# Experts' scatter as a one-hot matmul in fp32r with the rows in two parts, mixing weights applied per slot

### What is the reference?

```python
def moe_swiglu(x, router, wg, wu, wd):
    xt = x.reshape(b * t, d)
    logits = (xt @ router).astype(F32)
    top_val, top_idx = lax.top_k(logits, TOP_K)
    top_w = jax.nn.softmax(top_val, axis=-1)
    combine = jnp.einsum('nk,nke->ne', top_w, jax.nn.one_hot(top_idx, N_EXPERTS, dtype=F32)).astype(x.dtype)
    out = jnp.zeros_like(xt)
    for e in range(N_EXPERTS):
        out = out + combine[:, e:e + 1] * swiglu(xt, wg[e], wu[e], wd[e])
    return out.reshape(b, t, d)
```

### What was edited?

The mixing weights leave the one-hot. The transposed matrix now has only zeros and ones and is held in fp32r; the output rows are held as a high and a low part in fp32r, and each scatter is two matmuls. The weight of each slot comes from two one-column matmuls (the gather's one-hot by the column of the tokens' weights) and is applied as the rows leave PSUM, by ScalarE for the high part and by VectorE for the low part. The one-hot that is transposed is the gather's own, so a separate one isn't made any more, and the next expert's one-hot waits until the transposes are done. The bank of the rows is now set free by VectorE.

```diff
-        YROW = view(bigB, 3072, D)
         GM = view(bigA, 0, 2, P)
-        SM = view(bigA, 256, 2, P)
-        SMT = view(bigA, 512, 2, P)
+        WTOK = view(bigA, 256, 2, 1)
...
+        SMT, YH, YL = over("SMT", "bigA", 512, [P, 2, P]), over("YH", "bigB", 3072, [P, D]), over("YL", "hT", 2048, [P, D])
...
                 def scatter(i, b, n):
                     o, full = bank_ready(b, n)
                     t, c = i // 2, i % 2
-                    pe.matmul(o[:, :], SMT[:, t, :], YROW[:, 512 * c:512 * (c + 1)], start=True, stop=True).then_inc(full, 1)
+                    pe.matmul(o[:, :], SMT[:, t, :], YH[:, 512 * c:512 * (c + 1)], start=True, stop=False)
+                    pe.matmul(o[:, :], SMT[:, t, :], YL[:, 512 * c:512 * (c + 1)], start=False, stop=True).then_inc(full, 1)
...
                             for t in range(2):
-                                mm = pe.transpose(o[:, t * P:(t + 1) * P], SM[:, t, :], ident)
+                                pe.transpose(o[:, t * P:(t + 1) * P], GM[:, t, :], ident)
+                            for t in range(2):
+                                mm = pe.matmul(o[:, 2 * P:2 * P + 1], GM[:, t, :], WTOK[:, t, :], start=t == 0, stop=t == 1)
                             mm.then_inc(full, 1)
...
-                            act.activation(SMT[:, :, :], bank[b][:, 0:2 * P].rearrange("p (t s) -> p t s", t=2), ACT.Copy)\
-                                .then_inc(bank_free[b], 1)
+                            act.activation(SMT[:, :, :], bank[b][:, 0:2 * P].rearrange("p (t s) -> p t s", t=2), ACT.Copy)
+                            act.activation(WSLOT[:, :], bank[b][:, 2 * P:2 * P + 1], ACT.Copy).then_inc(bank_free[b], 1)
...
                         if (m, j) == ("d", NJ - 1):
                             b, n = moe_at(p, e, "Y", c)
                             act.wait_ge(bank_full[b], n + 1)
-                            act.activation(YROW[:, 512 * c:512 * (c + 1)], bank[b][:, :], ACT.Copy).then_inc(bank_free[b], 1)
+                            if c == 0:
+                                bs, ns = moe_at(p, e, "ST")
+                                act.wait_ge(bank_free[bs], ns + 1)
+                            act.activation(YH[:, 512 * c:512 * (c + 1)], bank[b][:, :], ACT.Identity, scale=WSLOT[:, :])\
+                                .then_inc(sem("rows_rounded"), 1)
...
                             if j == 2:
-                                one_hot(SM, e, COMB).then_inc(sem("scatter_ready"), 1)
+                                dve.tensor_copy(WTOK[:, :, :], COMB[:, :, bass.ds(e, 1)]).then_inc(sem("scatter_ready"), 1)
                             if j == 4:
+                                b, n = moe_at(p, e, "ST")
+                                dve.wait_ge(bank_full[b], n + 1)
                                 one_hot(GM, e + 1, SELM).then_inc(sem("gather_ready"), 1)
...
+                        if (m, j) == ("d", NJ - 1):
+                            b, n = moe_at(p, e, "Y", c)
+                            dve.wait_ge(sem("rows_rounded"), e * 2 + (p * NE * 2 + c + 1))
+                            cols = slice(512 * c, 512 * (c + 1))
+                            dve.scalar_tensor_tensor(out=YL[:, cols], in0=bank[b][:, :], scalar=WSLOT[:, :],
+                                                     in1=YH[:, cols].bitcast(F32), op0=ALU.mult, op1=ALU.subtract).then_inc(bank_free[b], 1)
```

More of the change, by code:

```diff
@@ L422, in build @@
         RT = tiny(64).rearrange("p (k e) -> p k e", k=8)
-        MX, IDXF = tiny(8), tiny(4)
+        MX, IDXF, WSLOT = tiny(8), tiny(4), tiny(1)
         wts = tiny(4)
@@ L2052, in scattered @@
                     dve.tensor_tensor(y, bank[b][:, :], y, ALU.add).then_inc(bank_free[b], 1)
-                dve.memset(YROW[:, :], 0.0)
-                dve.memset(SMT[:, :, :], 0.0).then_inc(sem("moe_cleared"), 1)
+                dve.memset(YH[:, :].bitcast(F32), 0.0)
+                dve.memset(YL[:, :].bitcast(F32), 0.0)
+                dve.memset(SMT[:, :, :].bitcast(F32), 0.0).then_inc(sem("moe_cleared"), 1)
                 one_hot(GM, 0, SELM).then_inc(sem("gather_ready"), 1)
```

### What did one profiled run look like?

How to read it: one execution, slowest core, us unless ns; L and a number is a source line. 1 busy time by engine, 2 the same in 40 slices (tenths; PEclk the granted TensorE clock), 3 DMA queues, 4 the chain that set the end, 5 groups by cost and what they waited for, 6 DMA issues and landing times.

```text
span 2319.4 us, 28339 instructions
## 1 busy us (share of the span) xinstructions
PE 2209.3 (95%) x10512; PEld 1753.3 (76%) x10512; DVE 1460.7 (63%) x1636; ACT 1211.2 (52%) x1254; POOL 54.0 (2%) x105
## 2 busy tenths in 40 slices
PE   4998999989999999999898899999999999999998
PEld 2795666768888888797466787888888887878886
DVE  1436445453343333646355788888888888888887
ACT  2342444242322322433254577777777777777775
POOL 4000000000000000000000000000000000000000
PEclk9998889999999999999799899999999999999999
DMA  9224333223223222122442699999999999999994
GB/s 298 76 94 151 121 110 110 73 92 108 90 90 109 90 87 67 40 87 66 177 146 73 218 362 334 365 337 354 349 345 366 334 371 324 363 337 365 339 346 181
DMA packets 247204, 483.87 MB, mean 209 GB/s; under 512 B 8544, under 2 KB 21488, under 8 KB 247008
## 3 DMA queue, kind: packets, MB, share of 16 engines
q1 hardware_dynamic: 245056, 478.84, 58.4%
q0 software_dynamic: 1392, 1.99, 0.4%
q10 hardware_dynamic: 688, 2.15, 0.3%
HBM read 481.90 MB, written 1.05 MB: 208 GB/s over the span
## 4 chain that ended last, share of the span: by engine, by line
PE 87%; DVE 6%; ACT 3%; issue 2%; DMA 2%; SPq 1%; POOL 0%; DVEq 0%; ACTq 0%; POOLq 0%
PE bank L823 23%; PE bank L825 23%; PE bank L824 23%; PE bank L1015 3%; PE bank L998 2%; DMA ring<-in_mod_w 2%; PE bank L986 1%; PE bank L847 1%; PE bank L858 1%; PE bank L1141 1%; PE bank L839 1%; SPq L702 1%; PE bank L988 1%; PE bank L1169 1%; PE bank L983 1%
## 5 line engine op out<-in xcount | busy, mean ns | idle before, releaser
L595 DVE TENSOR_TENSOR W2L<-ring,W2H 128x2048 fp32r<-128x2048 f32 x126 | 288.6, 2290 | 119.8 <-ACT W2H L590 119.8
L595 DVE TENSOR_TENSOR W0L<-ring,W0H 128x2048 fp32r<-128x2048 f32 x126 | 288.7, 2291 | 112.1 <-ACT W0H L590 112.1
L595 DVE TENSOR_TENSOR W1L<-ring,W1H 128x2048 fp32r<-128x2048 f32 x126 | 288.3, 2288 | 95.3 <-ACT W1H L590 95.3
L590 ACT ACTIVATE W2H<-ring 128x2048 fp32r<-128x2048 f32 x126 | 241.7, 1918 | 160.4 <-PE bank L825 154.1
L590 ACT ACTIVATE W1H<-ring 128x2048 fp32r<-128x2048 f32 x126 | 241.7, 1918 | 121.9 <-PE bank L825 121.9
L590 ACT ACTIVATE W0H<-ring 128x2048 fp32r<-128x2048 f32 x126 | 241.7, 1918 | 52.2 <-PE bank L825 52.0
L823 PE MATMUL bank<-W1H,TH 128*128 128x512 f32 x560 | 222.4, 397 | 7.4 <-DVE TL L2068 7.4
L823 PE MATMUL bank<-W2H,TH 128*128 128x512 f32 x560 | 225.1, 402 | 0.0
L825 PE MATMUL bank<-W2H,TL 128*128 128x512 f32 x560 | 218.3, 390 | 0.0
L825 PE MATMUL bank<-W1H,TL 128*128 128x512 f32 x560 | 218.2, 390 | 0.0
L824 PE MATMUL bank<-W2L,TH 128*128 128x512 f32 x560 | 218.2, 390 | 0.0
(11 more groups left out here) (335 smaller groups left out, 3991.9 us busy)
## 6 DMA issues: line engine op xcount, KB each, us to landing
ring<-in_moe_wg SPq DMA_DIRECT2D x112, 1024.0 KB, 6.7
ring<-in_moe_wu SPq DMA_DIRECT2D x112, 1024.0 KB, 6.9
ring<-in_moe_wd SPq DMA_DIRECT2D x112, 1024.0 KB, 6.9
ring<-in_mod_w SPq DMA_DIRECT2D x48, 1024.0 KB, 7.7
ring<-in_ffn_wg SPq DMA_DIRECT2D x14, 1024.0 KB, 5.0
ring<-in_ffn_wu SPq DMA_DIRECT2D x14, 1024.0 KB, 5.0
ring<-in_ffn_wd SPq DMA_DIRECT2D x14, 1024.0 KB, 5.0
ring<-in_w_in SPq DMA_DIRECT2D x16, 768.0 KB, 4.3
```

Of the source, the lines that this page charges most:

```text
L590: act.activation(hi, raw, ACT.Copy).then_inc(split_hi, 1)
L595: dve.tensor_tensor(lo, raw, hi.bitcast(F32), ALU.subtract).then_inc(split_lo, 1)
```

### How fast was the old version?

| what | value |
|---|---|
| time, median of 3 runs | 2321.68 us (2318.31 to 2326.02) |
| the profiled execution's own time | 2321.62 us |
| its span in the profile | 2319.4 us |
| TensorE busy | 2209.3 us, 95% |
| VectorE busy | 1460.7 us, 63% |
| ScalarE busy | 1211.2 us, 52% |
| stretch of 126 us, one expert (1424 to 1550): TensorE, VectorE, ScalarE busy | 125.07, 108.78, 93.88 us |
| the same stretch: granted clock, DMA share, GB/s | 1.00, 0.97, 349 |
| chain that ended last: share of TensorE | 87% |
| scatter matmuls in the expert stage (two records for each) | 72 records, 592 ns mean |

### What happened to the run time?

New time over old: 0.9961, so close to no change.

The changed kernel takes 2311.86 us (median of 6 runs, 2309.10 to 2314.21) against 2320.78 us for the kernel before on the same chip. The ratio is 0.9961 with a 95% interval of 0.9945 to 0.9978, so it is faster by 0.39%. The two profiled executions have spans of 2319.4 and 2312.1 us, 7.3 us apart.

A forecast was written before the change was run, and what follows sets the result against it. The prediction took TensorE to bound the expert stage, about 126 us for each of eight experts. Scatters -12.5, one-column matmuls +4 and the new wait +3 gave -5.5 us, so 2316 us, range 2309 to 2323.

The forecast's parts named there:

- A change within 0.3%: Whole kernel: time within 0.3% of the kernel before, chance 0.56; faster by over 0.3% had 0.38, slower 0.06.
- A plain fp32 scatter holds TensorE for 0.85 us, two fp32r matmuls for 0.46, so each of 32 saves 0.39 us.: TensorE, expert stage: each scatter drops from 0.85 to 0.46 us; the 32 inside the loop save 12.5 us.
- The two one-column matmuls per expert cost 0.5 us.: TensorE, each expert: two added one-column fp32 matmuls, four weight loads, cost 0.5 us, 4 us in all.
- Some 0.36 us per expert turn into a wait behind the second scatter: TensorE after the first two scatters: it comes 0.78 us earlier, ScalarE doesn't move; 0.36 us per expert lost, some 3 us.
- VectorE's passes for the low part fit in: VectorE: two passes of 0.68 us each; one fits idle time, the other delays the split perhaps 0.25 us, unnoticed by TensorE.
- Nothing is gained at the very end.: Last scatters: wait about 0.9 us more, run in 2.8 instead of 3.67 us, then VectorE's additions set the pace.
- The strongest way to the other side: Where experts meet: no slack on ScalarE and VectorE, each next split 1.4 us late, TensorE waits; about 2328 us; slower 0.06.

### Why was the prediction right, and where its terms were off?

The change made the kernel faster because TensorE is the engine that sets the pace of the expert stage and its time in the scatters was halved. With the scatters back in plain fp32 and everything else of the change kept, the kernel took 2324.3 us instead of 2311.86, and an expert 126.59 us instead of 125.38; the kernel before has 126.14. The forecast was 2316 us with a range of 2309 to 2323; it took the right path and came out 4 us too high. It had 5.5 us of gain, where the medians have 8.9 and the profiled executions 7.3. A change within 0.3% was called likeliest. The measured one is 0.39% with an interval of 0.22% to 0.55%, so which side of 0.3% it is on isn't settled.

Two lines of the kernel before are needed for the first step: the first scatter, and the tile after the next, which starts twelve matmuls later (start us, duration us).

```profile
1427.67 1.02 PE L1141 MATMUL bank<-bigB,bigA 128*128 128x512 f32 x2
...
1431.30 0.39 PE L823 MATMUL bank<-W0H,TH 128*128 128x512 f32 x1
```

- *A plain fp32 scatter holds TensorE for 0.85 us, two fp32r matmuls for 0.46, so each of 32 saves 0.39 us.* Direction and mechanism were right, the size was too small. It was read from the start of the scatter to the second matmul behind it. From the scatter at 1427.67 to the tile at 1431.30 are 3.63 us, less the twelve matmuls of 0.227 us between: 0.91 us. The matmuls behind an fp32 one start slightly further apart for a while, and that was left out. In the changed kernel the same stretch is 3.17 us, so 0.45 us. Each scatter saves about 0.45 us, the 32 in the loop 14.4 us and not 12.5. The Trainium skill, "FP8 and Floating Point Precision", section "TensorE Precision Notes", says that true FP32 is done in four passes through the array; the trace agrees, as 0.91 us is four times 0.227 us.
- *The two one-column matmuls per expert cost 0.5 us.* Right: without them an expert took 124.94 us instead of 125.38, so 0.44 us, 3.5 us in all, and the kernel 2309.05 us.
- *Some 0.36 us per expert turn into a wait behind the second scatter, some 3 us in all, because ScalarE's chain with its table load doesn't move.* Right in place and cause, too small in size. In the changed kernel ScalarE has two table loads of 1.28 us, one after the other with a rounding between, in each of the first seven experts and none in the last; the forecast named only the one ahead of the silu. An expert of the seven took 125.48 us, the last one 124.82; with ScalarE's loop over the experts written out, which leaves no load where experts meet, each took 124.82. So the wait is worth 0.65 us in each of seven experts, 4.6 us in all. The forecast counted only the late start, which is 0.42 us in the trace. Besides, the first matmul of the late tile was followed by the next after 0.34 us instead of 0.23, and the tile before it lost 0.08 us in the same way, which makes 0.61. In the kernel before, the same edit left an expert at 126.14 us: TensorE came to that tile late enough.
- *VectorE's passes for the low part fit in; the second pushes a split by 0.25 us, which TensorE doesn't notice.* Right. They took 0.745 us each instead of 0.68. Against the scatter's start, which moved by 1.29 us, the split moved by 1.05, so it came 0.24 us later, ended at 1426.10 and was needed at 1426.83. ScalarE's pass rose from 0.598 to 0.690 us; it now takes a scale per partition, and its function is Identity in place of Copy, two things that no run separates. The Trainium skill, "ScalarE: Activation LUTs", section "What ACT_TABLE_LOAD costs", gives about 93 ns for an operand with one value per partition and 1283 ns for the load; the trace agrees with both, with 92 ns and 1283 ns. The same section has 2.66 us for every switch to a different set, a drain counted in. The trace differs: the instruction ahead of the load at 1427.16 had ended at 1427.14, and the next one starts at 1428.45, so the load holds ScalarE for 1.29 us. That the set was a different one isn't shown by the trace.
- *Nothing is gained at the very end.* Wrong by 0.7 us. The stretch behind the last gather went from 22.65 to 21.92 us. From ScalarE's last copy of rows to the end of the last addition it is 5.09 us before and 4.79 after, since the eight matmuls of the last scatters start within 1.7 us and VectorE's four additions run back to back; and the gap after the additions is 0.43 us shorter, which no run explains.
- *Not in the sum:* the additional memset ahead of the first gather, 1.08 us of delay; some 0.3 us less in the first gather's matmuls, whose cause wasn't tested; and the results of the routing, which come 1.39 us earlier in the profiled execution, in a part that the change doesn't touch.

By the measured terms an expert with table loads changes by -4 x 0.45 + 0.45 + 0.65 = -0.70 us, and the traces have 125.48 - 126.14 = -0.66; the last one changes by -4 x 0.45 + 0.45 = -1.35, and the traces have 124.82 - 126.14 = -1.32. Over all eight experts the terms were forecast as -12.5 + 4 + 3 = -5.5 us and are -14.4 + 3.6 + 4.6 = -6.2; the traces have -6.26, with the 0.3 us of the first gather in it. The saving was put 1.9 us too small and the wait 1.6 us too small. These two errors nearly cancel, so that this sum came out so close is in part luck.

The strongest way to the other side, VectorE's new passes making every next split late, didn't happen: VectorE had 1.07 and 0.82 us of idle time ahead of the two tiles that held TensorE up.

### What carries over to other kernels?

Where TensorE sets the pace, replacing an fp32 matmul by two fp32r ones pays half its time for each one, but only as long as the tile that comes next is ready. So look for the tile behind the shortened work and follow its preparation back to what really holds it, which here was ScalarE with table loads at the head of a loop, not VectorE or the weight stream, and not visible as a cost before the change. Measure an instruction's hold on TensorE over a whole tile, not up to the next start. And when a change is worth a few microseconds out of 2300, compare the distance between the same two instructions in two traces, and between passes of one trace that differ in the suspected cause.

### What did the runs show of the hardware that was not expected?

- Two of ScalarE's table loads came back in every pass of its loop over the experts. The changed kernel has 14 in the expert stage, seven at the weight split's line and seven at the silu's; with the loop written out there is one, ahead of the first silu, and behind it the rounding copies and the silus ran on without another. The Trainium skill, "ScalarE activation tables: per-element evaluation and per-set limits", section "Table sets in the compiler and the runtime", says that the back end places the loads per block, which fits if a loop's body counts as a block of its own; that it does is inferred here from the 14 loads that became one.
- The DMA share was 0.97 at 349 GB/s before, 0.98 at 351 after and 0.99 at 353 in the changed kernel with ScalarE's loop written out, and an expert still sped up by as much as TensorE's own terms said. A share near 1 was no sign here that the stream set the pace.
- The part of the kernel ahead of the experts, in which only one memset of 1.08 us was changed, moved between executions by more than the edits are worth: the first gather started at 1289.43 us before, 1289.12 after, 1286.73 in the changed kernel with the loop written out and 1295.85 in the kernel before with the same edit.
